# One more modulation row block on TensorE in each of the first four contraction blocks, with two w2 rows loaded earlier

### Which function is being tuned?

```python
cond = silu(c)
mod = (cond @ ada_w[layer] + ada_b[layer]).reshape(B_, N_MOD, D)
sh1, sc1, g1, sh2, sc2, g2, sh3, sc3, g3 = [mod[:, i] for i in range(N_MOD)]
h = modulate(rmsnorm(x, norm_g[layer, 0]), sh1, sc1)      # h * (1 + scale) + shift
x = x + 0.5 * g1[:, None, :] * swiglu(h, ff_w13[layer, 0], ff_w2[layer, 0])
# swiglu: a, b = split(h @ w13); (silu(a) * b) @ w2, with w13 1024 x 5632 and w2 2816 x 1024
```

### Which lines change?

`PE_TILES` gets one more row block per contraction block: row block 5 in the first, row block 3 in the other three. DVE's `summed_tiles` loses the same ones. Four edits of order come with it:

- `first_sum(1)` moves behind `unit_second(0, 1)`, as in the other contraction blocks.
- In block 1, ACT splits the second unit ahead of `first_high`.
- `x_mod` of blocks 2 and 3 is written by ACT, by a new `first_modulated` behind the third unit, and no longer by DVE; in block 2 DVE does the first row block of block 3 ahead of `first_low`.
- SP issues w2 rows 10 and 11 of the first SwiGLU ahead of the pieces of pair 4.

The pieces of the diff stand in the order of the code: the table, SP, ACT, DVE, PE.

```diff
-PE_TILES = ((1, 3, 7), (7,), (7,), (7,))
+PE_TILES = ((1, 3, 5, 7), (3, 7), (3, 7), (3, 7))
...
-                    if f == 0 and 1 <= p <= 3:
+                    if f == 0 and 1 <= p <= 4:
                         load_w2(0, 2 * p + 2)
                         load_w2(0, 2 * p + 3)
                     load_until(2 * (FFN_PAIR[f] + p) + 1)
...
-                        if f or p > 3:
+                        if f or p > 4:
                             load_w2(f, 2 * p + 2)
                             load_w2(f, 2 * p + 3)
...
+            def first_modulated(q):
+
+                for kk in range(2):
+                    j = 2 * q + kk
+                    nc.scalar.activation(x_mod[:, j, :], turned_pair(q, kk), ACT.Identity, bias=modc[:, 0, j:j + 1],
+                                         scale=acol[:, 0, j:j + 1]).then_inc(first_mod, 1)
...
             for q in range(QUARTERS):
                 unit_high(q, 0)
-                if q == 1:
-                    first_high(q)
                 unit_high(q, 1)
-                if q != 1:
-                    first_high(q)
+                first_high(q)
                 unit_high(q, 2)
+                if q > 1:
+                    first_modulated(q)
...
                 unit_low(q, 1)
+                if q == 1:
+                    first_modulated(q)
+                ahead = 1 if q == 2 else 0
+                if ahead:
+                    first_tile(q + 1, summed_tiles(q + 1)[0])
                 if q:
-                    first_modulated(q)
                     first_low(q)
                 if q < QUARTERS - 1:
-                    for j in summed_tiles(q + 1):
+                    for j in summed_tiles(q + 1)[ahead:]:
                         first_tile(q + 1, j)
                 unit_low(q, 2)
...
                     unit_second(q, 0)
                     pe.wait_ge(mod_red, q + 1)
                     first_rows(q + 1, PE_TILES[q + 1])
-                    if q == 0:
-                        first_sum(q + 1)
                     unit_second(q, 1)
-                    if q:
-                        first_sum(q + 1)
+                    first_sum(q + 1)
                     unit_second(q, 2)
```

### What does the profiler show before the change?

One profiled execution on the slowest core, in us unless ns is written; L12 is line 12 of the kernel. 1 busy time (PEld: TensorE's weight loads), 2 busy tenths in 40 slices (PEclk: granted clock), 3 DMA queues, 4 the chain that ended last, 5 costly groups with the idle time before them and its releaser, 6 DMA issues.

```text
span 932.9 us, 11282 instructions
## 1 busy us (share of the span) xinstructions
PE 923.7 (99%) x4381; PEld 762.5 (82%) x4381; DVE 711.0 (76%) x719; ACT 459.1 (49%) x639; POOL 110.1 (12%) x177
## 2 busy tenths in 40 slices
PE   9999999999999999999999999999999999999998
PEld 7778888888878888888888888888888888888886
DVE  4889789986989868798887778788768888553544
ACT  4365442445767757343443473452564572443421
POOL 1011112101531100111111001111100110000000
PEclk9999999999999999999999999999999999999999
DMA  9999989978644668999999459986776498564221
GB/s 317 349 362 374 379 312 326 376 247 216 239 147 165 227 209 282 330 317 346 336 317 341 136 188 327 313 290 220 265 247 219 153 337 282 181 201 160 90 91 46
DMA packets 151765, 239.27 MB, mean 256 GB/s; under 512 B 14752, under 2 KB 114848, under 8 KB 151584
## 3 DMA queue, kind: packets, MB, share of 16 engines
q1 hardware_dynamic: 132272, 169.17, 54.5%
q0 software_dynamic: 18864, 69.21, 20.7%
q10 hardware_dynamic: 576, 0.17, 0.1%
HBM read 237.48 MB, written 1.05 MB: 256 GB/s over the span
## 4 chain that ended last, share of the span: by engine, by line
PE 65%; DVE 2%; ACT 1%; issue 1%; POOL 0%; DVEq 0%; POOLq 0%; ACTq 0%
PE ps L1792 42%; PE ps L1997 6%; PE ps L1992 6%; PE ps L1993 6%; PE ps L1957 2%; PE ps L2254 1%; PE ps L1784 1%; PE ps L2007 0%; DVE acc L1251 0%; DVE xn L1338 0%; PE ps L2121 0%; DVE x L1342 0%; PE ps L1914 0%; PE ps L1913 0%; PE ps L1923 0%
## 5 line engine op out<-in xcount | busy, mean ns | idle before, releaser
L1792 PE MATMUL ps<-hi,hT_hi 128*128 128x512 f32 (+1 forms) x788 | 310.6, 394 | 0.8 <-DVE hT_hi L1386 0.8
L1792 PE MATMUL ps<-hi,hT_lo 128*128 128x512 f32 (+1 forms) x788 | 305.9, 388 | 0.0
L1792 PE MATMUL ps<-lo,hT_hi 128*128 128x512 f32 (+1 forms) x772 | 299.1, 387 | 0.0
L1792 PEld LDWEIGHTS ps<-hi,hT_hi 128*128 128x128 f32 x788 | 148.1, 188 | 31.3 <-issue 2.6
L1792 PEld LDWEIGHTS ps<-hi,hT_lo 128*128 128x128 f32 x788 | 147.9, 188 | 30.8 <-DVE hT_lo L1389 0.2
L1188 DVE TENSOR_TENSOR lo<-raw,hi 128x2048 fp32r<-128x2048 f32 (+1 forms) x69 | 155.4, 2256 | 23.0 <-ACT hi L765 22.9
L1792 PEld LDWEIGHTS ps<-lo,hT_hi 128*128 128x128 f32 x772 | 145.2, 188 | 28.6 <-issue 0.2
L765 ACT ACTIVATE hi<-raw 128x2048 fp32r<-128x2048 f32 (+1 forms) x69 | 130.5, 1891 | 8.7 <-DMA raw<-in_ff_w 5.8
L658 POOL DMA_DIRECT2D ada<-in_ada_w x128 | 69.0, 539 | 470.5 <-DVE acc L1251 172.4
L1251 DVE SCALAR_TENSOR_TENSOR acc<-ada,cond,acc 128x1024 f32<-128x1024 f32 x70 | 89.8, 1282 | 6.6 <-DMA ada<-in_ada_w 2.5
L1188 DVE TENSOR_TENSOR lo<-arena,hi 128x2048 fp32r<-128x2048 f32 x29 | 66.4, 2289 | 13.9 <-ACT hi L765 13.9
(11 more groups left out here) (234 smaller groups left out, 1202.5 us busy)
## 6 DMA issues: line engine op xcount, KB each, us to landing
ada<-in_ada_w POOLq DMA_DIRECT2D x128, 512.0 KB, 6.5
raw<-in_ff_w SPq DMA_DIRECT2D x51, 1024.0 KB, 7.6
raw<-in_ff_w SPq DMA_DIRECT2D x96, 512.0 KB, 6.5
arena<-in_ff_w SPq DMA_DIRECT2D x29, 1024.0 KB, 6.9
raw<-in_w_in SPq DMA_DIRECT2D x12, 1024.0 KB, 5.1
ada<-in_ada_w SPq DMA_DIRECT2D x8, 512.0 KB, 8.7
arena<-in_ada_w SPq DMA_DIRECT2D x8, 512.0 KB, 9.0
raw<-in_w_out SPq DMA_DIRECT2D x4, 1024.0 KB, 6.2
```

The source lines that it names most:

```text
L1792: ins = mm(out, a, b, start=first and m == 0, stop=last and m == len(pairs) - 1, skip_group_check=shared)
```

### How long did it take before?

| what | before |
|---|---|
| time, median of 3 runs | 933.71 us (932.67 to 934.66) |
| the profiled execution's own time | 934.97 us |
| its span | 932.9 us |
| PE busy | 923.7 us, 99% |
| DVE busy | 711.0 us, 76% |
| ACT busy | 459.1 us, 49% |
| mean granted clock of PE | 0.998 |

### What was expected?

PE was taken as the bound: +1.16 us before `w2` less 0.38 gave +0.78, plus 1.33 per clock fall. Laid on the median 933.71, 935.82 to 937.15, middle 936.5 us; range 934.4 to 938.4.

### What happened to the run time?

Change in run time: +0.49%.

The changed kernel took 938.96 us in the median of four runs (936.70 to 939.57), the kernel before 933.19 beside it (932.46 to 934.66): ratio 1.0049, 95% interval 1.0035 to 1.0062. A second measurement, of eight runs, gave 936.60 us (935.51 to 939.83), against 933.99 for the kernel before there: 1.0033, 1.0020 to 1.0045. Slower by 0.3 to 0.5%; 936.5 us and 0.30% had been predicted. The predicted range was 934.4 to 938.4: the second median lies in it, the first, 938.96, 0.56 above it.

What follows compares the result with a forecast made beforehand.

Steps and rivals of the forecast that it cites:

- What bounds the kernel: PE, busy 923.7 of 932.9 us; what the first pairs lose or gain by 61.20 us, the kernel loses or gains.
- The row blocks, 0.89 us each: Four added row blocks on PE in the first pairs cost 0.89 us each, 3.56 us of PE.
- the prediction's other estimate: By the skill's 25 ns per small matmul, a row block would cost 0.2 us, the four 0.8; not adopted.
- The walk: Step through blocks 0 to 3 on PE: first `w2` matmul at 62.36, 1.16 us later, without a fall of the clock.
- The falls of the clock, "between as many as before and one more": At the borders PE's clock drops to 1.2 GHz, each fall adding 1.33 us; main case, 935.8 to 937.2, chance 0.62.
- Where and how much: Clock falls were looked for at the three borders between contraction blocks, at 1.33 us each.
- The w2 rows, -0.38: Issuing w2 rows 10 and 11 first removes ACT's 6.31 us wait and PE's at 136.34 us, gaining 0.38 us.
- The thin cover behind row 11: A piece queued on SP behind w2 row 11 lands at 129 us, before ACT takes it at 130.57.
- No fall at all: Rival: in the new kernel the clock stays up as PE idles less; +0.78 us, 934.5 us, chance 0.17.
- Two falls more: Rival: the borders being all alike, the clock falls two more times than before; 938.5 us, chance 0.09.
- DVE's pace: Rival: DVE, not PE, sets the pace of the blocks, PE's 3.56 us filling waits; 932.0 us, chance 0.05.
- Late pieces: Rival: at pair 6 PE waits 1 to 3 us for a piece behind row 11; 937.5 to 939, chance 0.04.

Runs made afterwards that it cites:

- e4_wide: The changed kernel with the old row-block table and four wide matmuls of ones, result unused, where each added row block stood; 935.82 us, ratio 1.0021.
- e9_again: The changed kernel, unaltered, measured once more; 936.60 us, ratio 1.0033 to the kernel before.
- e10_pieces: The changed kernel with w2 rows 10 and 11 back in their old place behind the pieces; 937.31 us, ratio 1.0034.
- e1_tiles: The kernel before with the new PE_TILES table alone, all orders as before; 936.55 us, ratio 1.0035.
- e3_w2rows: The kernel before with only the SP edit, w2 rows 10 and 11 ahead of the pieces; 933.97 us, ratio 1.0005.
- e2_orders: The changed kernel's orders on DVE, ACT and PE with the old table and old place of the w2 rows; 933.19 us, ratio 0.9994.
- e8_early: The changed kernel's orders, old table and w2 row place, each border's one row block moved ahead of the third low part; 933.98 us, ratio 1.0000.
- e11_second: The changed kernel's orders, old table and w2 row place, each border's one row block moved ahead of the first second part; 933.68 us, ratio 0.9995.
- e7_three: The changed kernel with a third row block, row block 1, on PE at each of the three borders; 942.63 us, ratio 1.0097.

### Why was the prediction right, point by point?

**What bounds the kernel.** Right: over thirteen traces the stretch from the first `w2` matmul to the end is 870.6 to 872.5 us, and what the first pairs lose the kernel loses.

**The row blocks, 0.89 us each.** Right: two in 1.84 us at each border. Each of the sixteen records has a weight load of its own (at 27.89 us, 16 of them in 1.98 us on PEld), which the prediction's other estimate left out. That estimate of 0.2 us by the Trainium skill's gap for small matmuls (TensorE: Matmul & The Clock Gate, "Back-to-back issue gap") has the row against it here as before.

**The walk.** Right to 0.3 us. It put the first `w2` matmul at 62.36 without a fall, 52.13 us after the first row block at 10.23; e4_wide, where the clock held, measured 51.87. In the changed kernel itself the distances behind block 0 are those forecast: row blocks to sum 2.73 (forecast 2.72), sum to high part 2.17 (2.18), high to low part 2.93 in block 1 and 3.12, 3.13 in blocks 2 and 3 (2.95, 3.13, 3.13), the rest 6.03 (6.03). What was off is block 0: from the first row block to the sum 6.16 us were forecast, and e4_wide and both traces of the changed kernel measured 5.73 to 5.77, since the transposes between the row blocks (L1811) took 1.94 us there and 2.29 in the trace of before. Of the waits forecast for the low parts of blocks 2 and 3, 0.1 to 0.3, the first trace has one of 0.16 in block 3, and e9_again one of 0.16 in either. DVE holds no sum any more.

**The falls of the clock, "between as many as before and one more".** Right if time at half clock is counted in falls of the size of the one before; the number of places is not shown. Taking a mean clock of 0.999 or 1.000 for none, 0.997 and 0.998 for one (as in the profiled execution of before), 0.995 and 0.996 for two and 0.993 and 0.994 for three, the 83 runs of the kernel before beside the experiments have 1.0 on average (21 none, 41 one, 21 two), the twelve of the changed kernel 1.6 (seven one, three two, two three). This is read from means, so it is a count by sizes, not by places: the profiled execution at 0.996, two falls by this count, has a single stretch of double length. By the same count the medians of the kernel before go from 932.77 us over 933.89 to 935.17, 1.1 and 1.3 a fall, near the 1.33 of the prediction. The seven runs of the changed kernel with one fall have a median of 936.16 us; the forecast for as many falls as before was 935.82.

**Where and how much.** Half wrong. The prediction looked for the falls at the three borders. Both profiled executions of the changed kernel show them in block 0, where three row blocks and the sum already stood and a fourth was added; those of e10_pieces and e1_tiles, which have the same table, have theirs at the border into block 2. And 1.33 us is not the price of each: against e4_wide's walk it was 0.62 in e10_pieces, where waits of 0.19 and less took part of it up, 1.30 in e9_again, where block 0 has no wait to fill, and 2.92 for the longer stretch in the first profiled execution. The upper bound is the time that the windows show missing: 1.71 (e9_again, 17 to 21 us: 3 x 0.44 + 1 x 0.39) and 3.42. The first median, 2.5 us above the forecast, came with this term: two of its four runs had two falls by the count above, one had three.

**The w2 rows, -0.38.** Wrong: the gain did not come (e3_w2rows, e10_pieces). The wait at 136 is also gone in e1_tiles, e2_orders and e10_pieces, which leave these rows in place, so w2 row 10 was not what decided it: ACT waited 3.6 to 4.2 us for the row in these, 6.31 in the earlier trace rows, and that was early enough. Waits of 0.18 to 0.59 on PE at 203 to 209 us stand in four of the thirteen traces, with the edit and without it, behind a wait of ACT for a w2 row of 0.96 to 1.61 us (0.56 to 0.97 in the other nine). What makes that transfer early or late in one execution stays open. The thin cover behind row 11 held.

**The rivals.** *No fall at all:* did not happen, in none of twelve runs, and its price was too low: +0.78 us was forecast (934.5), and e4_wide, which stands for it, lies 2.17 above the kernel before (935.82, 933.65). Profile against profile the 0.78 fits (935.74 for e4_wide, 934.97 before). What failed is to lay it on the median: the profiled execution of before was itself 1.1 us above the median of the runs with one fall. With one fall, 936.16 is only 0.34 above e4_wide, where 1.33 had been added; so a base 1.3 us too low and a first fall 1.0 too dear cancel, and it is partly luck that the sum came out so near. The rival would have followed from idle time as the cause. The runs speak against that: e8_early and e11_second wait on PE in the first pairs for up to 0.71 us at a time and have no fall in any run, while in the changed kernel the clock fell with PE busy. The rule of the Trainium skill (TensorE: Matmul & The Clock Gate, "Why this matters for your kernels") on idle gaps does not cover these falls. *Two falls more:* by the count of sizes, two of twelve runs, at 939.57 and 939.83. *DVE's pace:* refuted by e7_three and by DVE's 4.14 us of waiting. *Late pieces:* no wait on PE for one.

That densely placed one-column matmuls bring the falls is shown by e4_wide (wide ones in place of the added row blocks: none), e8_early and e11_second (farther apart: none) and e7_three (more of them: more). In e4_wide the wide matmuls also stand between a row block and its sum, so that fewer small ones and a larger distance come together there. Whether the row blocks or the sum matter more was not tried, and why the falls differ in place and length from one execution to the next stays open.

### What carries over to other kernels?

On an engine that is busy for 99% of the span, work taken over from another engine costs its full duration less the waits that it can fill; here 3.56 us filled 1.0 (waits of 1.72 became 0.73), and DVE then stood idle. Count, beside the duration, what small matmuls do to TensorE's clock: here, with matmuls of one column close together, the wide ones behind them ran at 1.2 GHz for some 3 to 7 us, and the price depends on whether something else was waited for in that stretch. If one kernel's runs lie in steps of 1 to 2 us, look at the granted clock run by run, before a difference of medians is put down to an edit.

### What was not expected of the hardware?

The clock fell in either kernel with hardly a gap on PE: in the changed one PE was busy for 2.00 of 2.00 us from 15 us on, when it fell, and for the 6.00 us at half clock behind; in the kernel before for 0.92 of 1.00 us from 39 us on. The same program loses a different time to it from run to run: by the count above the kernel before has none, one or two falls, at 932.3 to 936.5 us. At half clock five matmuls with 512 columns went from 1.40 to 2.48 us, and the sum's eight records with one column slowed too, from 0.95 to 1.70 in e7_three:

```profile
44.29 1.70 PE L1832 MATMUL ps<-ones,acc 128*128 128x1 f32 x8
```

So they depend on the clock that they bring down.
